# Value matmuls in batches of three key tiles in place of six

### What does this kernel compute?

```python
def one_block(qblk):
    s = jnp.einsum('bqkgd,blkd->bkgql', qblk, k).astype(jnp.float32) * scale
    p = jax.nn.softmax(s, axis=-1).astype(v.dtype)
    return jnp.einsum('bkgql,blkd->bqkgd', p, v)
```

### What does the change do?

One constant changes. By it TensorE runs the value matmuls after every third key tile, six times a block in place of three times; the count of finished batches that frees tiles of the exponential ring goes up in steps of three tiles. The constant also places the end of the block before: its denominator matmuls, the reciprocal and normalisation on VectorE and the rounding to the high part on ScalarE move from key tile 5 to key tile 2, and the subtraction that gives the low part from tile 6 to tile 3 (tiles counted from 0).

```diff
         NSB = HM * PER_HEAD
-        BATCH = 6
+        BATCH = 3
         NBATCH = KT // BATCH
```

### Where does the old version spend its time?

How to read it: one execution, slowest core, us unless ns; L and a number is a source line. 1 busy time by engine, 2 the same in 40 slices (tenths; PEclk the granted TensorE clock), 3 DMA queues, 4 the chain that set the end, 5 groups by cost and what they waited for, 6 DMA issues and landing times. The chain is left out here.

```text
span 3188.7 us, 43201 instructions
## 1 busy us (share of the span) xinstructions
PE 3000.8 (94%) x15921; PEld 2236.5 (70%) x15921; DVE 2299.3 (72%) x3198; ACT 1340.3 (42%) x1903; POOL 1369.5 (43%) x817
## 2 busy tenths in 40 slices
PE   5999967999999999999999988999999999999997
PEld 3888854555555555565566876888788888888786
DVE  4444457777776877777767878777677767887778
ACT  3232232434344344444443435555555544433441
POOL 1333302576675866765653325333333224323420
PEclk7999987999999999999999998999999999999998
DMA  6133389234342233321315787444644387887773
GB/s 251 58 90 90 89 285 253 74 73 100 91 99 79 60 81 91 87 71 27 74 34 187 249 283 304 149 146 182 267 148 158 145 317 289 312 312 292 283 285 141
DMA packets 245964, 526.54 MB, mean 165 GB/s; under 512 B 29648, under 2 KB 104784, under 8 KB 234576
## 3 DMA queue, kind: packets, MB, share of 16 engines
q1 hardware_dynamic: 238928, 496.52, 47.9%
q10 hardware_dynamic: 6848, 27.53, 2.2%
HBM read 363.19 MB, written 160.76 MB: 164 GB/s over the span
## 5 line engine op out<-in xcount | busy, mean ns | idle before, releaser
L1234 DVE TENSOR_REDUCE h_mpart<-a_mx 128x1 f32<-128x512 f32 x920 | 532.2, 631 | 247.8 <-PE a_mx L1341 241.0
L1168 POOL TENSOR_TENSOR a_acc_p<-a_acc_p,a_pf 128x1024 f32<-128x1024 f32 x240 | 581.5, 2423 | 223.2 <-ACT a_pf L1213 197.0
L1213 ACT ACTIVATE a_pf<-o_y 128x1024 f32<-128x1024 f32 x432 | 443.3, 1027 | 468.8 <-PE o_y L1375 463.1
L2384 PE MATMUL f_bank<-slots,f_wx 128*128 128x512 f32 x2304 | 534.1, 392 | 14.2 <-DMA slots<-s_uc 8.7
L2392 PE MATMUL f_bank<-slots 128*128 128x512 f32 x2352 | 537.4, 389 | 4.4 <-DVE slots L2163 4.4
L2384 PEld LDWEIGHTS f_bank<-slots,f_wx 128*128 128x128 f32 x2304 | 436.3, 190 | 107.0 <-DMA slots<-s_uc 9.9
L2392 PEld LDWEIGHTS f_bank<-slots 128*128 128x128 f32 x2352 | 441.1, 188 | 97.5 <-DVE slots L2163 6.0
L2330 POOL TENSOR_TENSOR f_work<-raw_rows 128x512 f32<-128x512 f32 x160 | 220.4, 1379 | 380.9 <-DVE f_wx L2156 369.1
L2339 POOL TENSOR_TENSOR f_y<-f_y,raw_rows 128x1024 f32<-128x1024 f32 x72 | 198.0, 2750 | 340.4 <-DMA raw_rows<-in_w 340.4
L2177 DVE TENSOR_TENSOR f_work<-f_work,f_bank 128x512 f32<-128x512 f32 x256 | 174.4, 681 | 135.9 <-ACT f_work L2055 125.1
L548 PE MATMUL p_main<-win_hi,u_hi 128*128 128x512 f32 (+2 forms) x528 | 197.7, 374 | 15.1 <-PEq L75 14.4
(11 more groups left out here) (275 smaller groups left out, 5406.0 us busy)
## 6 DMA issues: line engine op xcount, KB each, us to landing
raw_rows<-s_hx SPq DMA_DIRECT2D x112, 512.0 KB, 4.1
f_y<-in_w SPq DMA_DIRECT2D x104, 512.0 KB, 5.3
raw_rows<-in_w SPq DMA_DIRECT2D x72, 512.0 KB, 5.8
raw_rows<-in_w SPq DMA_DIRECT2D x32, 1024.0 KB, 4.9
s_hx<-stream SPq DMA_DIRECT2D x128, 256.0 KB, 2.7
s_hx<-f_work SPq DMA_DIRECT2D x96, 256.0 KB, 2.1
raw_rows<-in_w_ada SPq DMA_DIRECT2D x8, 2048.0 KB, 8.9
low<-s_mix SPq DMA_DIRECT2D x32, 512.0 KB, 5.4
```

The costliest lines, as they stand in the source:

```text
L1168: nc.gpsimd.tensor_tensor(acc[:, :], left[:, :], pf[(b * KT + kt) % NPF][:, :], ALU.add).then_inc(added_p, 1)
L1213: nc.scalar.activation(pf[n % NPF][:, :], sc[n % 2][:, :], ACT.Exp, scale=SCALES[0 if is_mla(b) else 1]).then_inc(exped, 1)
L1234: nc.vector.reduce_max(mpart[b % 2][:, s + 4 * half, k:k + 1], bank(("pair", c), half)[:, 0:CHUNKS[k][1]], AX.X).then_inc(mx_read, 1)
L2384: mm = nc.tensor.matmul(by_pair(bank[:, m % 8, :]), w[:, k], x[s][:, :, k * P:(k + 1) * P], start=(k == 0 and j == 0), stop=(k == 3 and j ...
```

### What were the times without the change?

| | before |
|---|---|
| median of three runs | 3192.33 us (3189.28 to 3192.74) |
| profiled execution's own time | 3190.5 us |
| its span in the trace | 3188.7 us |
| TensorE (PE) matmul busy | 3000.8 us, 94% |
| VectorE (DVE) busy | 2299.3 us, 72% |
| ScalarE (ACT) busy | 1340.3 us, 42% |
| GpSimd (POOL) busy | 1369.5 us, 43% |

### What was expected?

TensorE was taken to set the pace, VectorE a close second. From 3192 us, 20 us for switches plus 24 us for the moved end less 12 us of relief gave 3224 us, range 3195 to 3260.

### Faster or slower?

| | before | after |
|---|---|---|
| median (20 runs each) | 3192.74 us | 3199.09 us |
| lowest to highest | 3184.23 to 3202.15 | 3192.53 to 3208.27 |
| span of the profiled execution | 3188.7 us | 3198.4 us |
| TensorE (PE) busy | 3000.8 us | 3029.9 us |
| VectorE (DVE) busy | 2299.3 us | 2260.6 us |

What follows compares the result with a forecast made beforehand.

Steps and rivals of the forecast that it cites:

- The switches: Attention on TensorE: value batches doubled from 72 to 144, each extra switch 0.3 us, about 20 us in all.
- the slow opening: Four score matmuls opening a stretch on TensorE: 0.57 us to the next group, against 0.46 us inside it.
- small gaps: TensorE, at either side of a value batch: a small gap, counted within the 0.3 us estimated for a switch.
- The moved end: Denominators at the third key tile: three value tiles cover 2.65 us; about 1 us more waiting a block, near 24 us.
- The relief: VectorE in attention: shorter score stretches leave less backlog, giving back 12 us of the 28 us of waits.
- The other side: Nearly all 28 us of waits removed, switch only 0.15 us (11 us), reciprocal hidden: about 3177 us; faster given 0.12.

### Why was the prediction wrong in size?

The forecast was 3224 us, 32 us slower; the kernel got 6.4 us slower. The direction was right. Its sum had three terms: 20 us for 72 more switches between score and value matmuls, 24 us for the end of a block moved to key tile 2, and 12 us given back by VectorE.

The main cause of the measured outcome: the 72 extra switches cost about 33 us, and all but 6 us of that came back, most of it because one VectorE subtraction, the one that gives the low part, got short in the GQA blocks (those of the grouped heads; the MLA blocks are those of the latent heads), so that TensorE no longer waited behind it (TensorE's waits for row maxima fell from 43.3 to 23.4 us over attention).

Measured by these runs, the price of the switches was 13 us too low and the time given back about 15 us too low, and that these two errors nearly cancel is luck. What is left of the miss of 25 us is nearly all the moved end.

**The switches: right in kind, too cheap.** They were priced at 0.3 us, 20 us in all. With VectorE's reads of the maxima cut to 128 columns, so that it hardly stood in the way, batches of three took 3136.4 us and batches of six 3103.0 us, with the end of the block in its old place in both: 33 us, 0.46 us a switch. The forecast counted the slow opening (0.1 us) and small gaps; the trace shows three parts: the value batch itself (two of 2.73 us for one of 5.30 us, 0.16 us), the opening, and an entry of 0.1 to 0.3 us. Up to 4 us of the 33 are longer waits for exponentials (2.2 to 5.9 us) and no part of a switch. The Trainium skill, "TensorEngine Tiling (Array Packing)", section Key Properties, says that changing the tiling mode drains TensorE; the gaps on both sides of these batches, where 64-row pairs change to 64-column pairs, agree, and the page gives no price.

**The moved end: the step that failed.** It was given 24 us, about 1 us a block, on the ground that three value tiles (2.65 us) cover less of the reciprocal and the normalisation (4.05 us) than six. Batches of three with the end left in its old place took 2.9 us more than the kernel before, on an interval that reaches 6.4 us, and the full change 6.4 us more: the move is worth some 3.5 us, not told apart from nothing. With VectorE's reads of the maxima cut to 128 columns it was worth nothing (3135.6 us with the end moved, 3136.4 us without). The mechanism is real where nothing covers it: with batches of six and the end at tile 2, so with no value matmul behind the denominators, the kernel took 71 us more, and TensorE waited 46.9 us on the normalisation itself and ran at a lower mean clock. What the forecast missed is that TensorE does not need the held bank at once: after 2.7 us of values come about 0.6 us of opening scores and one pair in the two banks that are free, and by then the normalisation is all but done: in the MLA block shown it ended 0.05 us before the next pair of maxima matmuls began. That wait comes to 4.4 us over the whole changed kernel, on weight loads.

**The relief: right in kind, less than half its size.** 12 us were expected back, out of about 28 us of waits that TensorE's matmuls showed in the last three quarters of attention. By the sum it was about 27 us (33 less 6, the moved end put at nothing). The waits of the matmuls are too small a measure. With VectorE's reads cut to 128 columns the kernel with batches of six got 86 us faster, twice the 43.3 us of such waits in all of attention. Some 10 us of that are the clock; for the rest, where only one of the two halves waits for a bank the other goes on and TensorE counts as busy. How much that comes to is not shown; TensorE's busy time over attention fell by 46 us, the clock's part included.

The biggest single piece of what VectorE held back was the subtraction that gives the low part. It stood between the reads of the maxima and took 2.38 us in the median; put directly behind the normalisation with nothing else changed, the kernel took 36 us less. With batches of three the same subtraction took 0.69 us in the median, whether the end was moved or not, since in all eleven GQA blocks behind the first it now falls where GpSimd waits. Nothing in the forecast aimed at that: it is a matter of where the two engines' work happens to meet.

Block by block the sum comes out to 0.2 us. The first column is what the change did to the length of four neighbouring blocks, the second what batches of three did to the same blocks with the reads cut to 128 columns, so the switches alone, the third TensorE's wait behind the subtraction (all in us):

| block | the change | switches alone | wait, before and after |
|---|---|---|---|
| second GQA | -0.16 | +1.59 | 1.74, none |
| first MLA | +1.05 | +0.99 | 1.14, 1.10 |
| second MLA | +1.77 | +1.48 | 1.46, 1.55 |
| first GQA of the next round | -2.08 | +1.45 | 1.92, none |

In the first GQA block another 1.7 us came back because the clock no longer fell behind that wait. Over all of attention that makes 20 us of waits and about 5 us of clock (three stretches at the lower level in place of six) of the 27 us. In the MLA blocks the subtraction stayed long (2.20 and 2.82 us after the change), the wait stayed, and nothing came back: the shorter score stretches by themselves gave no relief that these rows show. The other rounds show nearly the same waits, up to the last two blocks. These lengths come from one profiled execution of each kernel.

**The other side.** It was said that the change would end faster if nearly all of the 28 us of waits went and a switch cost only 0.15 us. About as much time came back as was then asked for, though by another way, and the price of the switches alone kept the time on the slow side.

### What carries over to other kernels?

Before splitting a batch, price one whole switch from the trace: the time from one batch's start to the next work's start for a large and for a small batch, the slow opening, and the entry gap. Do not take an engine's idle time for all that another engine costs it, least of all where two halves wait separately. Look at which short operation stands in the middle of a busy engine's queue: moving one subtraction under the batch of another engine won 36 us, where regrouping the batches around it lost 6. And compare the granted clock of two stretches before comparing their lengths.

### What did the runs show of the hardware?

The same VectorE subtraction of two SBUF tiles (128x512) took 0.68 us where GpSimd stood idle at its start and 2.2 to 2.8 us where GpSimd was inside a row of additions of 2.4 us each. Before and after alike it then ended 0.55 us after the addition that was under way when it started (32 of 32 in these two kernels), so it took what that addition still had to run and 0.55 us more; in the kernel with the subtraction moved behind the normalisation it took 0.91 us where the addition had 0.36 us left. VectorE's normalisation, which reads one operand from PSUM, stayed at 0.69 us. The Trainium skill, "GPSIMD Engine Reference", section Specifications, names contention of GpSimd with VectorE instructions that have two SBUF inputs; this trace agrees, and puts the price at up to 2.15 us for one instruction (2.83 less 0.68 us).

The granted TensorE clock fell for short stretches within attention. In the kernel before the change each of the six in its blocks stood behind a wait of TensorE of 1.72 to 2.14 us for VectorE, so such a wait can cost more than its length; five other waits as long were followed by no fall. In the changed kernel one value batch of three tiles took 4.49 us in place of 2.79 us, right behind a wait of 1.55 us for VectorE; over that batch the mean granted clock was 0.61, so a part of it ran at the lower level, 1.2 GHz (stretch, us, busy PE, PEld, DVE, ACT, POOL, granted clock, DMA share, GB/s):

```profile
1296.90:1301.30 4.40, 4.40 (x13) 1.15 (x12) 1.30 (x3) 0.00 (x0) 3.46 (x2) 0.61 0.91 219
```

That is 1.7 us, a quarter of the whole measured difference, in one batch; the same profile has three such batches (two more at 0.61 and 0.62). So blocks of single executions are to be compared where the clock is the same in both, or with this price beside them.
